# Retention heads: an earlier copy of one row of v, and transposes of the sample tile moved into a projection unit

**Profiler page.** The page is one execution under the profiler, slowest core; times in us unless marked ns, Lnnn a source line. Parts: engine busy times, 40 slices in busy tenths (PEclk is TensorE's granted clock), DMA queues, the critical chain, the costliest instruction groups (busy, mean ns, idle before and its releaser), DMA issues.

```text
span 3021.9 us, 52444 instructions
## 1 busy us (share of the span) xinstructions
PE 2855.9 (95%) x21215; PEld 2636.8 (87%) x21215; DVE 1372.5 (45%) x1999; ACT 761.1 (25%) x1164; POOL 205.5 (7%) x298
## 2 busy tenths in 40 slices
PE   7999999999999899999999999999978867999999
PEld 7999998787877699999988899999955546999999
DVE  4434433535354644344432442444568843543342
ACT  3211222222222222122313221222235522321121
POOL 0000003212121000000002000000010031000000
PEclk9999999999999899999999999999979989999999
DMA  3222222334242323222326122232140064222222
GB/s 113 81 86 77 91 90 91 119 119 146 93 166 70 119 79 95 71 83 95 110 65 240 56 86 81 77 94 76 56 154 1 2 201 135 70 83 87 75 86 89
DMA packets 83119, 287.58 MB, mean 95 GB/s; under 512 B 10464, under 2 KB 18720, under 8 KB 82352
## 3 DMA queue, kind: packets, MB, share of 16 engines
q1 hardware_dynamic: 64224, 212.37, 22.3%
q0 software_dynamic: 18768, 73.42, 7.1%
HBM read 260.97 MB, written 33.16 MB: 97 GB/s over the span
## 4 chain that ended last, share of the span: by engine, by line
PE 85%; DVE 6%; issue 2%; DMA 2%; ACT 2%; POOL 1%; POOLq 1%; ACTq 0%; DVEq 0%
PE ps L426 71%; PE ps L643 4%; DVE att_stats L1730 1%; PE ps L1264 1%; PE ps L1240 1%; DVE probs L1742 1%; PE ps L694 1%; PE ps L1632 1%; DVE probs_T L1752 1%; DMA out_state_s<-sample_state 1%; DMA sample_state<-in_state 1%; ACT w_high L304 1%; PE ps L1117 1%; DMA cmp_pages<-in_pages_cmp 1%; PE ps L686 1%
## 5 line engine op out<-in xcount | busy, mean ns | idle before, releaser
L309 DVE TENSOR_TENSOR w_low<-w_staged,w_high 128x1024 fp32r<-128x1024 f32 (+1 forms) x334 | 443.4, 1328 | 540.1 <-ACT w_high L304 530.2
L304 ACT ACTIVATE w_high<-w_staged 128x1024 fp32r<-128x1024 f32 (+1 forms) x334 | 372.3, 1115 | 1068.6 <-PE ps L426 941.0
L426 PE MATMUL ps<-xh_f,w_high 128*128 128x288 f32 x2816 | 612.0, 298 | 29.1 <-DVE xl_f L404 20.6
L426 PE MATMUL ps<-xl_f,w_high 128*128 128x288 f32 x2816 | 609.3, 297 | 0.0
L426 PE MATMUL ps<-xh_f,w_low 128*128 128x288 f32 x2816 | 609.0, 297 | 0.0
L426 PEld LDWEIGHTS ps<-xh_f,w_high 128*128 128x128 f32 x2816 | 457.2, 190 | 33.1 <-issue 24.2
L426 PEld LDWEIGHTS ps<-xl_f,w_high 128*128 128x128 f32 x2816 | 456.9, 190 | 0.0
L426 PEld LDWEIGHTS ps<-xh_f,w_low 128*128 128x128 f32 x2816 | 456.5, 190 | 0.0
L426 PE MATMUL ps<-hl,w_high 128*128 128x288 f32 x1408 | 302.7, 296 | 0.0
L426 PE MATMUL ps<-hh,w_low 128*128 128x288 f32 x1408 | 302.6, 296 | 0.0
L426 PE MATMUL ps<-hh,w_high 128*128 128x288 f32 x1408 | 302.6, 296 | 0.0
(11 more groups left out here) (371 smaller groups left out, 3620.4 us busy)
## 6 DMA issues: line engine op xcount, KB each, us to landing
w_staged<-in_wa SPq DMA_DIRECT2D x270, 512.0 KB, 3.6
w_staged<-in_wb SPq DMA_DIRECT2D x64, 704.0 KB, 4.0
sample_state<-in_state POOLq DMA_DIRECT2D x32, 512.0 KB, 7.1
out_state_s<-sample_state POOLq DMA_DIRECT2D x32, 512.0 KB, 4.3
cmp_pages<-in_pages_cmp POOLq DMA_DIRECT2D x36, 256.0 KB, 4.7
cmp_pages<-in_pages_cmp SPq DMA_DIRECT2D x28, 256.0 KB, 4.6
k_pages<-in_pages_k SPq DMA_DIRECT2D x32, 128.0 KB, 3.5
v_pages<-in_pages_v POOLq DMA_DIRECT2D x32, 128.0 KB, 3.8
```

Source lines behind the costliest of these rows:

```text
L304: act.activation(wh[:, slot, 0:size], wf[:, slot, 0:size], ACT.Copy).then_inc(hi_ready, 1)
L309: dve.tensor_tensor(wl[:, slot, 0:size], wf[:, slot, 0:size], wh[:, slot, 0:size].bitcast(F32), ALU.subtract).then_inc(lo_ready, 1)
L426: mm = pe.matmul(ps[:, out + h, 0:HALF], w[:, slot, cols:cols + P], m[:, h * HALF:(h + 1) * HALF], start=(first and n == 0), stop=(last an ...
```

**Starting point.**

- median of 3 executions: 3025.99 us
- lowest, highest: 3011.61, 3028.83 us
- span of the profiled execution (its time without the profile is not listed apart): 3021.9 us
- TensorE busy: 2855.9 us (95%)
- VectorE, ScalarE, GpSimd busy: 1372.5, 761.1, 205.5 us
- mean granted TensorE clock: 0.975
- share of TensorE in the chain that ended last: 85%

**Task.**

```python
def retention(xn, w_in, w_out, s0, pos):
    b, t, _ = xn.shape
    q, k, v, g = jnp.split(xn @ w_in, [D_MODEL, 2 * D_MODEL, 4 * D_MODEL], axis=-1)
    ...
    s_fin, o = lax.scan(step, s0.astype(jnp.float32), (to_chunks(q), to_chunks(k), to_chunks(v)))
    o = o.swapaxes(0, 1).reshape(b, t, RET_HEADS, RET_DV)
    mu = jnp.mean(o, axis=-1, keepdims=True)
    var = jnp.mean(jnp.square(o - mu), axis=-1, keepdims=True)
    o = ((o - mu) * lax.rsqrt(var + EPS)).reshape(b, t, 2 * D_MODEL).astype(xn.dtype)
    return (jax.nn.silu(g) * o) @ w_out, s_fin
```

**Modification.** TensorE's transposes of tile 4 go, in the three heads that have a next query unit, into that head's second query unit behind its k = 5 products. ACT copies the sample row of v before it splits the fourth of the blocks in that loop, and writes the high part of tile 4 before it copies the second query half out of PSUM. `split_high` itself waits for `w_used`, the wait that stood there before.

```diff
             past_part(1)
             if more:
-                unit_pe(pe, u0 + 11, 1, a1 + 3, KT, xh_r, xl_r)
-            turned(4)
+                unit_pe(pe, u0 + 11, 1, a1 + 3, KT, xh_r, xl_r, lambda k: turned(4) if k == 5 else None)
+            else:
+                turned(4)
...
-            for i in range(4):
+            for i in range(3):
                 split_high(act, u0 + 4 + i, i % 2, UA)
             act.wait_ge(row_done, h + 1)
             act.activation(rv[0:ST, 4, :], ps[0:ST, 0, :], ACT.Copy, scale=rt[0:ST, 4:5]).then_inc(free[0], 1)
-            act.wait_ge(w_used, u0 + 6)
+            split_high(act, u0 + 7, 1, UA)
...
             root(4)
+            high(4)
             if more:
                 act.wait_ge(w_used, u0 + 12)
                 act.activation(wide(rraw[:, 1, :]), bank2(2), ACT.Copy).then_inc(free[1], 1)
-            high(4)
```

**Effect.** Run time went down by 0.65%.

| | before | after |
|---|---|---|
| median of 14 executions each | 3024.77 us | 3004.22 us |
| lowest, highest | 3011.61, 3028.83 us | 2977.7, 3011.62 us |
| ratio, 95% interval | | 0.9935 [0.9914, 0.9956] |
| profiled execution: span | 3021.9 us | 3008.6 us |
| profiled execution: its own time | not listed apart | 3010.3 us |

The account below looks back on a forecast made before the run. TensorE was taken to set the pace in retention. Terms of 7.5 us, some 5 to 6 us and up to 3 us summed to 12 to 16 us, likeliest 14, so 3012 us; range 2996 to 3024 us.

Parts of the forecast that it names:

- The row copy: Sample row of v copied ahead of the last weight split: four TensorE stops of 1.87 us go, all 7.5 us back.
- The transposes: Sample tile transposed inside the second query unit, three heads: 2.2 us stops shrink to 0.6 or less, some 5 to 6 us.
- 2.83 us chain: Sample tile, first transpose to first output matmul: 2.83 us; started at 575.69 us it ends near 578.5.
- The clock: First head, lower granted clock behind both stops, about 1.7 us lost each: up to 3 us more may come back.
- The way to end slower: Late normalisation stops TensorE at the transposes 4.9 us in three heads: 7 us more, 3033 us; chance of slower 0.06.

**Why the prediction was right.**

The main cause of the measured gain is idle time of TensorE in the retention heads. Seven stops, 14.2 us together, are gone from its waits: four of 1.87 us on the copy of the sample row of v, and three of 2.2 us on the split of the sample tile of the gated output. Retention took 596.3 us before and 579.6 us after, 16.7 us less; the kernel became 19.7 us faster by the ratio (13.3 to 26.0). Two stretches at the lower granted clock behind such stops, some 3.4 us, are gone with them, and a wait for loads that grew took 2.3 us back.

**The row copy.** The forecast took all four stops, 7.5 us, and nothing late behind them. That is what happened: the copy ends 1.6 us before the last matmul of v starts. With the row copy changed alone the kernel took 0.9975 of the time before (7.6 us less), and no other wait grew by more than 0.1 us. Retention was 8.4 us shorter in its profile, in spite of 2.0 us lost to a stretch at the lower clock that lies ahead of the first changed place.

**The transposes.** The forecast shrank each 2.2 us stop to 0.6 us or less, 5 to 6 us in all. The stop vanished whole, 6.7 us. The term was a little too small: its 2.83 us chain still held 1.14 us for VectorE's low part, run beside GpSimd's rotary work. In the new order GpSimd starts later (575.48 us, behind the low part's end at 574.43), and the low part takes 0.42 us. With this part alone, retention was 6.8 us shorter. The forecast did not see that ScalarE's order is half of the part: with the transposes moved but the high part again behind the query copy, the stop was 2.66 us, above the 2.23 us of before; with ScalarE's order alone it was 1.52 us.

**The clock.** Up to 3 us more were given to the two stretches at a lower granted clock in the first head, 1.7 us each: (1 - 0.66) x 5 us and (1 - 0.57) x 4 us. Both are at 1.00 after. Such stretches stood behind 2 of the 7 stops of 1.87 to 2.23 us before and behind none of those places after. With one part of the change alone they stood behind 1 of 3 and 2 of 4 such stops, and the one with the row copy changed alone was in the third head; behind three stops of 1.52 us there were none, and behind three of 2.66 us there were three. So which stop is followed by one was not to be foreseen, and that this pair of profiles gives back the whole of this term is partly luck. The Trainium skill, "TensorE: Matmul & The Clock Gate", section "HAM oscillation — how this bites in real kernels", says that a wait of TensorE, in its example for a DMA, can drop its clock and make the next tile start at the lower rate. These runs agree in part: of the 14 stops of 1.87 to 2.23 us in these three kernels, 5 were followed by a lower clock.

**What was not foreseen.** TensorE's wait for the sample states' loads grew from 1.3 to 3.6 us and took back 2.3 us. It was 0.7 to 1.5 us in all five variants of the change, so that it belongs to the change is not shown. The terms give 7.5 + 6.7 + 3.4 - 2.3 = 15.3 of the 16.7 us. Most of the other 1.4 us is that a stop costs more than the idle time listed for it. From the matmul of the second head that waits for the state to that of the third head, at a granted clock of 1.00, the kernel before took 143.07 us:

```profile
702.05 0.50 PE L667 MATMUL ps<-oh_r,k_by_token_h 128*128 128x512 f32 x1 [1.01 <-DVE state L899]
...
845.12 0.50 PE L667 MATMUL ps<-oh_r,k_by_token_h 128*128 128x512 f32 x1 [1.01 <-DVE state L899]
```

From the first head to the second, also at 1.00, the kernel after took 138.86 us, 0.25 us of them a wait for the sample states' loads:

```profile
554.04 0.50 PE L667 MATMUL ps<-oh_r,k_by_token_h 128*128 128x512 f32 x1 [1.01 <-DVE state L900]
...
692.90 0.50 PE L667 MATMUL ps<-oh_r,k_by_token_h 128*128 128x512 f32 x1 [1.01 <-DVE state L900]
```

Without that wait the head is 4.46 us shorter, where its two stops had 1.87 + 2.23 = 4.10 us of idle time. The 0.36 us more, in three heads, are 1.1 us; the last 0.3 us stay unexplained.

**The way to end slower.** The feared stop inside the unit, at transposes too early for their input, does not occur behind the k = 5 products: the input is written 0.3 us before. Moved behind k = 3 it does occur, at about 1.3 us in three heads, and even then the kernel was as fast (0.9938).

**The size.** 14 us was forecast as likeliest, with 3012 us; the median came out at 3004.22, inside a range (2996 to 3024) that the spread of 17 us in the executions before had made wide. The interval of the gain just holds 14 us, which is 0.46% of the time: the forecast leaned to a change within 0.5% (0.48) over a larger gain (0.46), and 0.65% came out. The 3 us between the 16.7 us in retention and the 19.7 us of the ratio cannot be pinned to the change: outside retention, profiled executions of code that is alike there took between 2403.5 us (with the row copy changed alone) and 2429.0 us (the kernel after).

**What to carry to other kernels.**

A stop of TensorE at the border of two units can be taken out whole if the late link is small and its input is ready earlier: put it in the queue ahead of the long operation that waits for the border anyway. For a chain across engines, move every link of it, TensorE's and ScalarE's: one link alone brought 0.7 us a stop or made the stop longer, both together brought 2.2 us. Count a small gain in its own stage, between two rows of the timeline, when whole executions differ by more than the gain, and look there for stretches at a lower clock that the change did not touch: one of them hid 2.0 us of the row copy's gain.

**What the runs showed of the hardware.**

VectorE's low part of the sample tile, 128x256 with two inputs in SBUF, takes 0.42 us alone, 1.14 us with a GpSimd tensor_tensor started 0.54 us earlier (before the change), and 1.49 us with one started 0.18 us earlier. In both cases it ends just behind the end of the GpSimd operation (579.96 after 579.68, 576.50 after 576.23 us). The Trainium skill, "SBUF — State Buffer", section "Who interferes with whom", says that a VectorE instruction with two SBUF inputs and a GpSimd instruction that reads SBUF share one read interface, and of such a shared port that the one that comes first holds it for its whole instruction. These ends agree.

TensorE's pace is not fixed by the granted clock alone. In the same 80 us of the FFN, both at a granted clock of 1.00 and busy throughout, the trace of the kernel before has 602 matmul records (first line) and that of the kernel with the row copy changed alone 618 (second line):

```profile
1160.00:1240.00 80.00, 80.00 (x602) 1.00 0.27 87
```

```profile
1160.00:1240.00 80.00, 80.00 (x618) 1.00 0.27 89
```

The mean of one was 296 ns there in the first and 292 ns in the second, and the FFN and K/V stages together took 631.2 and 617.4 us. The two kernels do not differ there. The pace can change within one execution: the kernel with the row copy changed alone ran at 296 ns both from 100 to 430 us and from 2750 to 2950 us. What sets the faster pace is open; it is one source of the spread between executions.
